# Key remainders of the third and fourth pair on VectorE, and the end of the next pair's token shift behind them

## The chip, the cores and the metric

The kernel runs on one core of one Trainium2 chip, as one program in one launch. The metric is the device time of one execution in microseconds. The median of three runs of the kernel before is 1435.37 us (1433.45 to 1438.01).

## The reference, cut to what matters

The program is one decoder block: 256 tokens of width 1024, two token mixers side by side (GLA and RWKV-7), gates that merge them, and a mixture of 32 experts. The change touches the RWKV-7 mixer and one of the projections into it.

```python
z = h @ w_in                                  # h: 256 x 1024, float32
prev = jnp.pad(z_rwkv, ((0, 0), (1, 0), (0, 0)))[:, :-1]
u = z_rwkv + mu * (prev - z_rwkv)             # the token shift
r, k, v, xw, xa, xg = _split(u, ...)
kk = (kf * k_k).reshape(hs)
kk = kk / jnp.maximum(jnp.sqrt(jnp.sum(kk * kk, axis=-1, keepdims=True)), 1e-12)
def step(state, inp):                         # per head, 64 x 64 state
    sa = jnp.einsum('bhij,bhj->bhi', state, a_t)
    state = state * w_t[:, :, None, :] + sa[..., None] * b_t[:, :, None, :] + v_t[..., None] * k_t[:, :, None, :]
    y_t = jnp.einsum('bhij,bhj->bhi', state, r_t)
```

The scan is computed in chunks of 64 tokens. Each chunk needs the inverse of a 64x64 unit triangular matrix for every head.

## The kernel before, in words

**Blocks and rounds.** Four rounds, `round_(it)`, each handle a "pair": four RWKV heads (256 columns) and one GLA head. While TensorE does the small products of round `it`, it also projects the weights of the next pair. A weight block is 1024x256 float32 and is named by kind and pair: `rk` (keys), `rr`, `rv`, `qk`, `gv`, `og`, then the gates `ga`, `gb`. The third pair's key block is `("rk", 2)`, the fourth's `("rk", 3)`. `STEPS` says how many eighths of a projection tile TensorE does at each named point of a round; `("rk", 2)` begins at the point `pt` of round 0, just behind the inversion, and `("rk", 3)` at `pt` of round 1.

**Splitting a block.** A projection is done in float32r with three products: high part of the weights by high part of the input, by low part of the input, and low part of the weights by high part of the input. ScalarE copies a block to its high part `w_hi` (L792). The remainder `w_lo`, block minus high part, takes four subtractions of 128x512, each with two operands in SBUF: on GpSimd (L714), or on VectorE (L1213) for the blocks listed in `VECTOR_SPLITS`. `await_lo` makes TensorE wait for the quarter that it needs.

**The inversion.** It goes by levels 2, 4, 8, 16, 32. At a level TensorE makes the product Z from N and T (L1938), ScalarE copies it to SBUF (L975), TensorE makes the next T (L1938) and the next G (L1948), and VectorE copies both under a mask (L1416, two instructions each). TensorE's next Z product waits for the two T copies. Between Z and T TensorE has some projection work, set by `STEPS`. The last level makes only G; then come the products Q and PT (L1976, L1985).

**What VectorE does between.** Behind the masked copies of each level, counted by `nth` from 0, VectorE takes three instructions of `shift_steps` (the next pair's token shift) while `nth < 4`, and one of `gla_products`. The token shift is twelve instructions: three differences (L1232, L1233), six blends (L1238), two scalings of the keys into `kk0` (L1246), and their squares `sq` (L1247). The squares raise `ksq_ready`. `key_sums` on TensorE (L1821) waits for that; it stands right behind the projection work of `pt`, ahead of the GLA scores and of the first state product.

**Order on GpSimd.** In round `it`: remainders of `og` of the next pair and of `rk` two pairs on, then `inverses_start` (two copies of `eye`, L673, which wait for the PT product), then the remainders of `rr`, `rv`, `qk`, and the ends of both mixers. Every engine executes in the order written; there is no scheduler.

Of the kernel before, what the change touches and what calls it, by code (L numbers as in the profile page):

```python
# [20 lines left out]
KD = D // P  # L21
# [42 lines left out]
)  # L64
VECTOR_SPLITS = (("rk", 0), ("rv", 0))


LAST_BANKS = (6, 1)
# [148 lines left out]
def bass_hybrid_gla_rwkv7_moe_block(  # L217
# [8 lines left out]
    with ExitStack() as ctx:  # L226
# [227 lines left out]
        def view(name, *shape):  # L454

            b = banks[bank_of[name]][:, :]
            if len(shape) == 2:
                return b[:, 0:shape[0] * shape[1]].rearrange("p (a b) -> p a b", a=shape[0])
            if len(shape) == 3:
                return b[:, 0:shape[0] * shape[1] * shape[2]].rearrange("p (a b c) -> p a b c", a=shape[0], b=shape[1])  # L460
            return b[:, 0:shape[0]]

        def await_filled(eng, name):
            eng.wait_ge(filled[bank_of[name]], nth_of[name] + 1)

        def await_drained(eng, name):
            eng.wait_ge(drained[bank_of[name]], nth_of[name] + 1)
# [23 lines left out]
        def await_lo(eng, n, k):  # L491

            if blocks[n] in VECTOR_SPLITS:
                eng.wait_ge(w_lo_by_vector, KD // 2 * VECTOR_SPLITS.index(blocks[n]) + k // 2 + 1)
            else:
                eng.wait_ge(w_lo_ready, KD // 2 * sum(b not in VECTOR_SPLITS for b in blocks[:n]) + k // 2 + 1)

        def w_parts(n):

            width = RANK if blocks[n][0] == "lr" else 256  # L500
            return w_hi[:, n % 2, :, 0:width], w_lo[:, n % WRING, :, 0:width], wring[:, n % WRING, :, 0:width]
# [144 lines left out]
        def _(pool):  # L646
# [59 lines left out]
            def split_lo(kind, it):  # L706

                if (kind, it) in VECTOR_SPLITS or (kind, it) not in block_index or block_index[(kind, it)] >= split_blocks:
                    return
# [430 lines left out]
        def _(dve):  # L1140
            steps = [0]

            def link(ins):

                steps[0] += 1
                ins.then_inc(dve_step, 1)
                dve.wait_ge(dve_step, steps[0])

            def drains(ins, name):
                ins.then_inc(drained[bank_of[name]], 1)  # L1150
                dve.wait_ge(drained[bank_of[name]], nth_of[name] + 1)
# [52 lines left out]
                        drains(ins, name)  # L1204
            bits_apart(range(2, 7))

            def split_lo(kind, it):

                n = block_index[(kind, it)]
                dve.wait_ge(w_hi_ready, n + 1)  # L1210
                hi, lo, slot = w_parts(n)
                for k in range(0, KD, 2):
                    dve.tensor_tensor(lo[:, k:k + 2, :], slot[:, k:k + 2, :], hi[:, k:k + 2, :].bitcast(F32),  # L1213
                                      ALU.subtract).then_inc(w_lo_by_vector, 1)

# [61 lines left out]
            def key_rstds(it):  # L1277

                await_drained(dve, ("ks", it))
                link(dve.tensor_scalar(roots[:, 8:16], roots[:, 8:16], 1e-12, None, ALU.max))  # L1280
                dve.reciprocal(roots[:, 8:16], roots[:, 8:16]).then_inc(key_rstd, 1)
# [86 lines left out]
            def gla_products(it):  # L1368

                par = it % 2  # L1370
                dve.wait_ge(gexp_ready, 6 * (it + 1))
                yield link(dve.tensor_tensor(gprod[0], gq[:, par, :], gtmp[0], ALU.mult))
                yield link(dve.tensor_tensor(gprod[1], gk[:, par, :], gtmp[1], ALU.mult))
                yield link(dve.tensor_tensor(gprod[3], gk[:, par, :], gtmp[3], ALU.mult))
                dve.tensor_tensor(gprod[2], gq[:, par, :], gtmp[2], ALU.mult).then_inc(gprep_ready, 1)
                yield dve.wait_ge(gprep_ready, it + 1)
                for j in range(2):
                    yield link(dve.tensor_tensor(og[:, par, j, :], og[:, par, j, :], dsh[:, 2 + 3 * j, :], ALU.mult))
                yield link(dve.memset(gsT, 0.0))

            def round_(it):
                n = it + 1 if it + 1 < ITERS else None

                def four(mask):
                    return mask.unsqueeze(1).broadcast_to([P, 4, CH])

                if it:
                    y_rstds(it - 1)
                dve.wait_ge(eye_ready, 2 * (it + 1))
                for kind, strict, incl in (("B", "N", "Mrb"), ("K", "Lak", "Mrk")):  # L1390
                    for hh in range(2):
                        name = ("L" + kind, it, hh)
                        i4 = slice(4 * hh, 4 * hh + 4)
                        await_filled(dve, name)
                        if kind == "B":
                            link(dve.copy_predicated(mats["G"][:, i4, :], four(up8[:, 0, :]), view(name, 4, 2, CH)[:, :, 0, :]))
                        if kind == "K" or hh == 0:
                            link(dve.tensor_tensor(mats[strict][:, i4, :], view(name, 4, 2, CH)[:, :, 0, :], four(below[:, :]), ALU.mult))
                        drains(dve.tensor_tensor(mats[incl][:, i4, :], view(name, 4, 2, CH)[:, :, 1, :], four(upto[:, :]),
                                                 ALU.mult), name)  # L1400
                name = ("LN", it)
                await_filled(dve, name)
                drains(dve.tensor_tensor(mats["N"][:, 4:8, :], view(name, 4, CH), four(below[:, :]), ALU.mult), name)
                for hh in range(2):
                    name = ("LL", it, hh)
                    await_filled(dve, name)
                    drains(dve.copy_predicated(mats["T"][:, 4 * hh:4 * hh + 4, :], four(low8[:, 0, :]), view(name, 4, CH)), name)
                products, moved = gla_products(it), shift_steps(n) if n else iter(())
                for _ in itertools.islice(products, 2):
                    pass  # L1410
                for lev, nth in zip(LEVELS[1:], range(len(LEVELS))):
                    for k, mask in (("T", low8), ("G", up8)):
                        for hh in range(2 if k == "G" or lev != LEVELS[-1] else 0):
                            name = (k, it, lev, hh)
                            await_filled(dve, name)
                            drains(dve.copy_predicated(mats[k][:, 4 * hh:4 * hh + 4, :], four(mask[:, nth + 1, :]),  # L1416
                                                       view(name, 4, CH)), name)
                    if nth < 4:
                        for _ in itertools.islice(moved, 3):
                            pass  # L1420
                        for _ in itertools.islice(products, 1):
                            pass
                await_drained(dve, ("Q", it))
                update(it, 0)
                for _ in products:
                    pass
                for _ in moved:
                    pass
                name = ("gs", it)
                await_filled(dve, name)  # L1430
                drains(dve.copy_predicated(gsT, upto8[:, :].unsqueeze(1).broadcast_to([P, NT, P]), view(name, 2, P)), name)
                state(it, 0)
                if n:
                    key_rstds(n)
                gla_state(it, 0)
                gla_state(it, 1)
                update(it, 1)
                gla_state(it, 2)
                if n:
                    modify(n)  # L1440
                    cumulate(n)
                state(it, 1)
                if n:
                    normalise(n)
                update(it, 2)
                await_drained(dve, ("ns", it))
                dve.reciprocal(roots[:, 16:18], roots[:, 16:18]).then_inc(gla_rstd, 1)
                halves_of = second_half(n) if n else iter(())
                for _ in itertools.islice(halves_of, 3):
                    pass  # L1450
                state(it, 2)
                for _ in itertools.islice(halves_of, 2):
                    pass
                update(it, 3)
                for _ in halves_of:
                    pass
                if n:
                    gla_decay(n)

            def y_rstds(it):  # L1460

                await_drained(dve, ("vs", it))
                dve.reciprocal(roots[:, 0:8], roots[:, 0:8]).then_inc(y_rstd, 1)
# [978 lines left out]
```

## Time and profile before

| | |
|---|---|
| Median of the runs | 1435.37 us |
| Profiled execution | 1438.42 us, of which the span is 1436.4 us |
| TensorE (PE) busy | 1298.2 us, 90% |
| VectorE (DVE) busy | 536.1 us, 37% |
| ScalarE (ACT) busy | 364.7 us, 25% |
| GpSimd (POOL) busy | 235.8 us, 16% |
| Mean DMA rate | 319 GB/s |

How to read it: the four rounds lie between about 100 and 400 us; in the profile's 40 slices of the span the DMA engines are lightly used until about 400 us, and close to full from there to the end, where the experts' weights come in. So the first part is set by the compute engines and the second by the transfers, and a busy share over the whole span says little of either. In the row of a timeline the first number is the start, the second the duration, and the bracket gives the idle time of that engine ahead of it and who ended it. Round 0 lies at about 100 to 178 us, round 1 at about 178 to 258 us.

### The profile page before, as it was taken

To read this page: it belongs to the slowest core of one execution; us is meant where nothing else is said; L and a number is where in the kernel's file an instruction comes from. 1 tells how busy PE (TensorE), PEld (TensorE's weight loads), DVE (VectorE), ACT (ScalarE), POOL (GpSimd) and SP (SyncE) were. 2 spreads that over 40 slices of the span, in tenths; PEclk is the share of its full clock that TensorE was granted. 3 is DMA by queue.
4 is the path that set the end of the run, shared out by engine and by line. 5 is a ranking of instruction groups with operands and counts; after the bars stand their busy time and mean duration, and the time that the engine had idled before them with its cause. 6 is when DMAs were issued, how large, how long until landed. Compare 5 with 4: busy or idle time off the path is not lost.

```text
span 1436.4 us, 24319 instructions
## 1 busy us (share of the span) xinstructions
PE 1298.2 (90%) x9977; PEld 721.8 (50%) x9977; DVE 536.1 (37%) x1059; ACT 364.7 (25%) x647; POOL 235.8 (16%) x202
## 2 busy tenths in 40 slices
PE   7978989999999999999889898889988998889986
PEld 7978878888899733333323332223333333323332
DVE  6757675755367513232212222123221322113223
ACT  4554746556454411010001100001000100001001
POOL 2773564637340100000000000000000000000000
PEclk9999999999999999999999999999999999999999
DMA  6532313222279899999999999999999999999994
GB/s 180 158 107 90 89 61 89 72 79 61 90 244 366 304 407 395 421 425 427 425 426 423 425 426 425 425 423 426 426 425 425 425 426 426 426 424 425 426 425 174
DMA packets 92283, 457.73 MB, mean 319 GB/s; under 512 B 7451, under 2 KB 57731, under 8 KB 59411
## 3 DMA queue, kind: packets, MB, share of 16 engines
q1 hardware_dynamic: 91984, 456.13, 78.9%
q8 instruction: 84, 1.38, 0.4%
q14 instruction: 20, 0.16, 0.0%
q10 hardware_dynamic: 195, 0.05, 0.0%
HBM read 455.12 MB, written 1.05 MB: 318 GB/s over the span
## 4 chain that ended last, share of the span: by engine, by line
DMA 44%; PE 42%; DVE 6%; ACT 3%; POOL 2%; issue 2%; SPq 0%; PEldq 0%; DVEq 0%; POOLq 0%; ACTq 0%
DMA w1s<-in_expert_w_dram 42%; PE pair L2297 14%; PE pair L1790 4%; PE bank L2340 4%; PE bank L1790 4%; POOL w_lo L714 2%; DVE mT L1416 1%; DMA wring<-in_w_in_dram 1%; PE bank L2260 1%; DMA wring<-in_w_out_dram 1%; ACT w_hi L792 1%; DVE u L1238 1%; PE bank L2293 1%; DVE u L1232 1%; PE pair L1938 1%
## 5 line engine op out<-in xcount | busy, mean ns | idle before, releaser
L2297 PE MATMUL pair<-w1s,xg 128*64 128x512 f32 x2048 | 479.5, 602 | 75.6 <-DMA w1s<-in_expert_w_dram 66.4
L2297 PEld LDWEIGHTS pair<-w1s,xg 128*64 128x64 f32 x2048 | 139.7, 137 | 353.6 <-issue 252.9
L2340 PE MATMUL bank<-w2s,actT 128*64 128x512 f32 x1024 | 226.7, 595 | 0.0
L714 POOL TENSOR_TENSOR w_lo<-wring,w_hi 128x512 fp32r<-128x512 f32 (+1 forms) x128 | 172.1, 1377 | 121.5 <-ACT w_hi L792 121.4
L1643 DVE TENSOR_SCALAR ehot<-headones,same 128x128 fp32r<-128x128 f32 x33 | 9.4, 286 | 391.5 <-PE pair L2297 391.5
L2340 PEld LDWEIGHTS bank<-w2s,actT 128*64 128x64 f32 x1024 | 70.8, 137 | 139.8 <-issue 139.8
L1098 ACT ACTIVATE work<-work 128x512 f32<-128x512 f32 x32 | 20.2, 632 | 451.7 <-DVE work L1664 451.7
L1689 DVE TENSOR_TENSOR xs<-xs,pair 128x512 f32<-128x512 f32 x126 | 80.7, 681 | 117.6 <-PE pair L2383 114.2
L1654 DVE SCALAR_TENSOR_TENSOR eo_lo<-bank,slot_gate,eo_hi 128x512 fp32r<-128x512 f32 x32 | 24.0, 750 | 188.6 <-ACT eo_hi L1107 188.6
L1107 ACT ACTIVATE eo_hi<-bank,slot_gate 128x512 fp32r<-128x512 f32 x32 | 22.0, 688 | 284.5 <-PE bank L2340 284.5
L1790 PE MATMUL pair<-hT_hi,w_hi 128*128 128x256 f32 x232 | 70.1, 302 | 4.1 <-DVE hT_lo L1198 4.1
L1790 PE MATMUL bank<-hT_hi,w_lo 128*128 128x256 f32 (+1 forms) x240 | 69.2, 288 | 4.6 <-POOL w_lo L714 4.6
L1790 PE MATMUL bank<-hT_hi,w_hi 128*128 128x256 f32 (+1 forms) x240 | 71.6, 298 | 0.0
L1790 PE MATMUL pair<-hT_hi,w_lo 128*128 128x256 f32 x232 | 67.3, 290 | 2.1 <-POOL w_lo L714 2.1
L1790 PE MATMUL bank<-hT_lo,w_hi 128*128 128x256 f32 (+1 forms) x240 | 67.5, 281 | 0.0
L1790 PE MATMUL pair<-hT_lo,w_hi 128*128 128x256 f32 x232 | 66.0, 284 | 0.0
L792 ACT ACTIVATE w_hi<-wring 128x2048 fp32r<-128x2048 f32 (+1 forms) x34 | 63.2, 1862 | 3.9 <-DMA wring<-in_w_in_dram 3.9
L2260 PE MATMUL bank<-sel,h_hi 128*128 128x256 f32 x136 | 38.1, 311 | 12.3 <-PE pair L2297 11.5
L1790 PEld LDWEIGHTS pair<-hT_hi,w_hi 128*128 128x128 f32 x232 | 45.1, 194 | 7.3 <-issue 6.2
L1790 PEld LDWEIGHTS bank<-hT_hi,w_lo 128*128 128x128 f32 (+1 forms) x240 | 44.9, 187 | 6.8 <-POOL w_lo L714 6.4
L2260 PEld LDWEIGHTS bank<-sel,h_hi 128*128 128x128 f32 x136 | 27.4, 202 | 40.0 <-issue 39.1
L1790 PEld LDWEIGHTS bank<-hT_hi,w_hi 128*128 128x128 f32 (+1 forms) x240 | 44.9, 187 | 3.7 <-issue 2.5
(511 smaller groups left out, 1963.3 us busy)
## 6 DMA issues: line engine op xcount, KB each, us to landing
w1s<-in_expert_w_dram SPq DMA_DIRECT2D x128, 2048.0 KB, 25.0
w2s<-in_expert_w_dram SPq DMA_DIRECT2D x124, 1024.0 KB, 23.2
wring<-in_w_in_dram SPq DMA_DIRECT2D x29, 1024.0 KB, 5.4
wring<-in_w_in_dram SPq DMA_DIRECT2D x8, 512.0 KB, 4.7
wring<-in_w_branch_a_dram SPq DMA_DIRECT2D x4, 1024.0 KB, 7.0
wring<-in_w_branch_b_dram SPq DMA_DIRECT2D x4, 1024.0 KB, 8.2
wring<-in_w_out_dram SPq DMA_DIRECT2D x4, 1024.0 KB, 8.5
w2s<-in_expert_w_dram SPq DMA_DIRECT2D x2, 2048.0 KB, 10.1
```

The costliest lines, as they stand in the source:

```text
L714: pool.tensor_tensor(lo[:, k:k + 2, :], slot[:, k:k + 2, :], hi[:, k:k + 2, :].bitcast(F32), ALU.subtract).then_inc(w_lo_ready, 1)
L792: act.activation(hi, slot, ACT.Copy).then_inc(w_hi_ready, 1)
L1098: act.activation(sgm, glu, ACT.Sigmoid, scale=1.702).then_inc(sgm_ready, 1)
L1107: act.activation(eo_hi[:, :], banks[5][:, :], ACT.Copy, scale=slot_gate[:, 0:1]).then_inc(eo_hi_ready, 1)
L1232: yield link(dve.tensor_tensor(u[:, r, :], zs[:, r, 0:T], zs[:, r, 1:T + 1], ALU.subtract))
L1238: ins = dve.scalar_tensor_tensor(out=dst, in0=dst, scalar=col(mu), in1=zs[:, n, 1:T + 1], op0=ALU.mult, op1=ALU.add)
L1654: dve.scalar_tensor_tensor(out=eo_lo[:, :], in0=banks[5][:, :], scalar=slot_gate[:, 0:1], in1=eo_hi[:, :].bitcast(F32), op0=ALU.mult, op1= ...
L1689: return dve.tensor_tensor(acc[:, n, 512 * h:512 * h + 512], acc[:, n, 512 * h:512 * h + 512], banks[bank + h][:, :], ALU.add)
L1790: last = pe.matmul(o, w[:, k, cols], h[:, k, :], start=first, stop=end_)
L2260: last = pe.matmul(o[:, k, :], h[:, tt, f0:2 * P * part + 2 * P:2], sel[:, tt, :, :].rearrange("p e s -> p (e s)"), start=(tt == 0 and h i ...
L2297: last = pe.matmul(banks[1 + j // 2][64 * (j % 2):64 * (j % 2) + 64, :], x[:, k, :], w1s[:, k, 512 * j:512 * j + 512], start=False, stop=( ...
L2340: last = pe.matmul(banks[5][64 * dh:64 * dh + 64, :], actT[:, 2 * q + b, 64 * half:64 * half + 64], w2[:, f, 512 * dh:512 * dh + 512], sta ...
```

## The change

The four subtractions of each of the blocks `("rk", 2)` and `("rk", 3)` move from GpSimd to VectorE. They are put behind the masked copies of `nth` 3 and `nth` 4 (levels 16 and 32), two instructions each, in rounds 0 and 1. At `nth` 3 they take the place of three instructions of the token shift. These, the two scalings and the squares of the next pair's keys, come now with the remainder of the generator, behind `update(it, 0)` and the clearing of `gsT`. Rounds 2 and 3 stay as they were.

```diff
-VECTOR_SPLITS = (("rk", 0), ("rv", 0))
+VECTOR_SPLITS = (("rk", 0), ("rv", 0), ("rk", 2), ("rk", 3))
...
-            def split_lo(kind, it):
+            def split_lo(kind, it, first=0, last=KD):
...
-                for k in range(0, KD, 2):
+                for k in range(first, last, 2):
...
-                    if nth < 4:
+                    if nth >= 3 and ("rk", it + 2) in VECTOR_SPLITS:
+                        split_lo("rk", it + 2, KD // 2 * (nth - 3), KD // 2 * (nth - 2))
+                    elif nth < 4:
                         for _ in itertools.islice(moved, 3):
                             pass
+                    if nth < 4:
                         for _ in itertools.islice(products, 1):
                             pass
```

VectorE in round 0, from the masked copies of level 16 on (`mG` is G, `kk`, `sq` are the end of the token shift, `Xs` is `update`, `gpart` is `gsT`, `og` is a step of the GLA products):

```order
 L1416 COPY_PREDICATED mG<-up,bank 128x256
-L1246 TENSOR_SCALAR kk<-u,pcol 128x256 x2
-L1247 TENSOR_TENSOR sq<-kk 128x512
+L1213 TENSOR_TENSOR w_lo<-wring,w_hi 128x512 x2
 L1378 TENSOR_TENSOR og<-og,dsh 128x256
 L1416 COPY_PREDICATED mG<-up,pair 128x256
 L1416 COPY_PREDICATED mG<-up,bank 128x256
+L1213 TENSOR_TENSOR w_lo<-wring,w_hi 128x512 x2
 L1359 COPY Xs<-Qs 64x2x128
 L1379 MEMSET gpart 128x256
+L1246 TENSOR_SCALAR kk<-u,pcol 128x256 x2
+L1247 TENSOR_TENSOR sq<-kk 128x512
```

Two subtractions stand where the keys' scalings and squares stood, two more ahead of `Xs`, and the three put-off instructions stand behind the clearing. Round 1 reads the same.

GpSimd from the start of round 0 to its `eye` copies (`w_lo` are remainders, `mT` and `mG` the `eye` copies of `inverses_start`):

```order
 L673 COPY mG<-eye 128x512
 L691 TENSOR_TENSOR bon<-bp,uv 128x512
-L714 TENSOR_TENSOR w_lo<-wring,w_hi 128x512 x16
+L714 TENSOR_TENSOR w_lo<-wring,w_hi 128x512 x12
 L673 COPY mT<-eye 128x512
 L673 COPY mG<-eye 128x512
```

The last four subtractions ahead of the copies are gone; in round 1 the group of eight becomes four.

## Rows read from the trace of the kernel before

**Rows 1.** Page, the chain that ended last, by engine.
```profile
DMA 44%; PE 42%; DVE 6%; ACT 3%; POOL 2%; issue 2%; SPq 0%; PEldq 0%; DVEq 0%; POOLq 0%; ACTq 0%
```
**Rows 2.** Waits of PE, 100:182, then 182:262: total us, times, longest.
```profile
PE pair L1938 <- DVE mT L1416: 3.1, 2, 2.8
...
PE pair L1938 <- DVE mT L1416: 3.8, 2, 2.4
```
**Rows 3.** Timeline of PE, round 0.
```profile
118.33 0.27 PE L1938 MATMUL pair<-mT,mN 64*64 64x64 f32 x2 [0.32 <-DVE mT L1416]
...
126.00 0.63 PE L1948 MATMUL bank<-mG,mZ 64*64 64x64 f32 x16
...
129.92 0.27 PE L1938 MATMUL pair<-mT,mN 64*64 64x64 f32 x2 [2.81 <-DVE mT L1416]
...
142.55 0.95 PE L1821 MATMUL bank<-headones,sq 128*128 128x2 f32 x8
```
**Rows 4.** Timeline of DVE, round 0.
```profile
123.66 3.69 DVE L1238 SCALAR_TENSOR_TENSOR u<-u,pcol,zs 128x256 f32<-128x256 f32 x3
127.39 1.37 DVE L1375 TENSOR_TENSOR chk<-gq,dsh 128x256 f32<-128x256 f32 x1
128.79 0.44 DVE L1416 COPY_PREDICATED mT<-low,pair 128x256 f32<-128x256 uint8 x1
...
130.70 0.49 DVE L1238 SCALAR_TENSOR_TENSOR u<-u,pcol,zs 128x256 f32<-128x256 f32 x1
...
138.66 0.44 DVE L1416 COPY_PREDICATED mG<-up,bank 128x256 f32<-128x256 uint8 x1
140.66 0.65 DVE L1359 COPY Xs<-Qs 64x256 f32<-64x256 f32 x1 [1.55 <-ACT Qs L978]
141.42 0.27 DVE L1379 MEMSET gpart<- 128x256 f32 x1
```
**Rows 5.** Timeline of POOL, rounds 0 and 1.
```profile
122.95 5.52 POOL L714 TENSOR_TENSOR w_lo<-wring,w_hi 128x512 fp32r<-128x512 f32 x4 [5.99 <-ACT w_hi L792]
...
141.10 0.68 POOL L673 COPY mG<-eye 128x512 f32<-128x512 f32 x1
141.74 4.96 POOL L714 TENSOR_TENSOR w_lo<-wring,w_hi 128x512 fp32r<-128x512 f32 x4
...
205.78 5.34 POOL L714 TENSOR_TENSOR w_lo<-wring,w_hi 128x512 fp32r<-128x512 f32 x4 [6.80 <-ACT w_hi L792]
...
223.67 4.96 POOL L714 TENSOR_TENSOR w_lo<-wring,w_hi 128x512 fp32r<-128x512 f32 x4 [2.18 <-ACT w_hi L792]
```
**Rows 6.** Timelines of DVE, then PE, round 1.
```profile
207.20 1.37 DVE L1238 SCALAR_TENSOR_TENSOR u<-u,pcol,zs 128x256 f32<-128x256 f32 x1
...
211.89 0.91 DVE L1416 COPY_PREDICATED mT<-low,pair 128x256 f32<-128x256 uint8 x2
...
221.13 0.27 DVE L1379 MEMSET gpart<- 128x256 f32 x1
...
213.02 0.69 PE L1938 MATMUL pair<-mT,mN 64*64 64x64 f32 x32 [2.40 <-DVE mT L1416]
...
222.27 0.95 PE L1821 MATMUL pair<-headones,sq 128*128 128x2 f32 x8
```
**Rows 7.** Lines 1213, 1246 and 1247 (ns min/median/max), and a timeline of DVE at 61 us.
```profile
L1213 DVE TENSOR_TENSOR w_lo<-wring,w_hi x8: 677/683/1762, 28.2 to 39.8; 128x512 fp32r<-128x512 f32 x8
...
L1246 DVE TENSOR_SCALAR kk<-u,pcol x8: 352/353/354, 58.6 to 292.1; 128x256 f32<-128x256 f32 x8
...
L1247 DVE TENSOR_TENSOR sq<-kk x4: 692/692/1665, 59.3 to 292.5; 128x512 f32<-128x512 f32 x4
...
61.03 2.55 DVE L1258 TENSOR_SCALAR km<-aa,pcol 128x256 f32<-128x256 f32 x2
```
**Rows 8.** Stretches: busy us of PE, PEld, DVE, ACT, POOL, granted clock, DMA share, GB/s.
```profile
210.00:220.00 10.00, 7.36 (x165) 6.82 (x161) 6.27 (x12) 0.99 (x3) 1.12 (x1) 0.83 0.01 3
330.00:340.00 10.00, 8.11 (x44) 7.91 (x44) 4.79 (x5) 7.47 (x13) 9.72 (x9) 0.68 0.19 65
```

## The prediction

> **What bounds the kernel now.** I read the chain of waits first. It lies 44% on DMA and 42% on TensorE, with 6% on VectorE [rows 1]. The DMA part is the experts' weights from about 400 us on; rounds 0 and 1, where the change is, lie before it, and there the chain is TensorE with pieces of VectorE. Their buffers are released only when both mixers are done, so I take a microsecond won or lost in a round to arrive at the end whole.
>
> Next I read TensorE's waits in the two rounds. In round 0 one wait for the masked T copies is 2.8 us long, in round 1 one is 2.4 us [rows 2]; the others of that kind are 1.4 us at most. Third, the timelines of the engines around both waits, to see why VectorE is late. In round 0 three blends take 3.69 us, 1.23 us each, and a product 1.37 us [rows 4]. The same blend takes 0.49 us at 130.70 [rows 4]. Between 122.95 and 128.47 GpSimd runs four subtractions [rows 5], and these are exactly the remainders of the third pair's keys. So VectorE isn't busy with work; it is held, about one GpSimd instruction (1.38 us) per instruction of its own. Its T copies start at 128.79 and TensorE idles 2.81 us up to 129.92 [rows 3, 4]. Round 1 repeats it with the fourth pair's keys: GpSimd runs from 205.78 for 5.34 us, a blend takes 1.37 us, the T copies start at 211.89, and TensorE idles 2.40 us [rows 5, 6].
>
> **What the change removes.** Four GpSimd subtractions in each round, and with them this hold. Round 0: from 123.66, three blends at 0.49 plus 0.03 between them and a product of about 0.45 end at 125.7 (as an estimate from the blend's row). TensorE's G products begin at 126.00, when its T product is issued, so T can be copied from about 126.2 and is done at 127.1 (two copies of 0.44). TensorE is through with G at 127.11, where its idle time now starts [rows 3]. What stays is a wait like that at 118.33, 0.32 us [rows 3], when VectorE was prompt. Gain 2.81 - 0.32 = 2.5 us. Round 1: from 207.20 the same four instructions end at about 209.1, and the two T copies (0.91 us) fit before TensorE goes idle at 210.62. Gain 2.40 - 0.32 = 2.1 us. Together 4.6 us. From the other side, the gain of a round is at least nothing (another engine could be late at the same point) and at most the whole waits, 5.2 us.
>
> **What it adds on VectorE.** Eight subtractions, at 0.68 us alone [rows 7]. The first two of a round (1.42 us with the gaps) take the place of two scalings and the squares, 2 x 0.35 + 0.69 = 1.4 us [rows 7], so level 32 sees no difference. The other two stand behind the last masked copy, which ends at 139.10, and are through at 140.5; the next instruction waits for Qs until 140.66, idle for 1.55 us [rows 4]. Cost nothing; if GpSimd's `eye` copies caught them it would be up to about 0.6 us. The blocks' high parts are long there (GpSimd started on them at 122.95 and 205.78). TensorE asks for the third and fourth quarter only after 141 us, so `await_lo` costs nothing; at worst one subtraction held to 1.76 us [rows 7] would make it 1.1 us.
>
> **What it puts off.** The scalings and squares now start behind the clearing, at 141.69. TensorE wants the squares at 142.55 [rows 3], and everything behind them in its queue waits too: the GLA scores, the first state product, the ranks of the next pair, with ScalarE's key root behind. Unheld, 2 x 0.35 + 0.69 and three gaps of 0.03 end at 143.2; with about 0.2 us to reach TensorE (T copies through at 129.70, TensorE at 129.92) that is a new wait of 0.8 us. But GpSimd's next remainders (`rr` of the third pair) start at 141.74 [rows 5], 0.02 us behind the first scaling, and run for 4.96 us. Held instructions show what then comes: a pair of scalings 2.55 us, 1.27 each, and squares 1.67 us [rows 7]. With the first scaling free and the others held: 0.35 + 1.27 + 1.67 + 0.06 = 3.35, end 145.1, wait 2.7 us. With all three held: 2.55 + 1.67 + 0.06 = 4.3, end 146.0, wait 3.65 us. I take 2.7, since the start times order the first two that way, and keep 0.8 and 3.65 as bounds.
>
> The Trainium skill ("SBUF — State Buffer", section "Who interferes with whom") says that a VectorE instruction with two SBUF inputs, or a scaling in its two-port form, and a GpSimd instruction that reads SBUF exclude each other, and that the one issued first keeps the port for its whole length. The trace agrees: 1.23 us for a blend of 0.49 us. It speaks against this change as much as for it. By it the second pair of subtractions could not hurt (`eye` copies start behind them), but the put-off scalings walk into a run of four GpSimd instructions; the sum by it would be the one I take.
>
> Round 1: the clearing ends at 221.40, and GpSimd starts its remainders only at 223.67 [rows 5, 6], as ScalarE makes that high part later. The three run free, end at 222.88, and TensorE, which wants them at 222.27 [rows 6], waits 0.8 us.
>
> **The clock.** Behind the 2.40 us of idle time in round 1 the granted clock fell: over 210 to 220 us its mean is 0.83 [rows 8]. Between its two levels, 2.4 and 1.2 GHz, that is 3.4 us at the lower one, and up to 1.7 us of TensorE's work lost. Behind the 2.81 us in round 0 nothing fell. From 330 to 340 us the mean is 0.68, at most 3.2 us lost, in a part that the change leaves alone [rows 8]. So of the two waits that the change takes away one cost 1.7 us, and the one of 2.7 us that it adds I charge with half of that: -1.7 + 0.85 = -0.85 us. Bounds: -1.7 (the fall goes, none comes) and +3.2 (one as long as that about 335 us comes in round 0).
>
> **Sum.** -2.5 - 2.1 + 2.7 + 0.8 - 0.85 = -1.95 us. On the profiled execution (1438.42, span 1436.4) that is 1436.5; it stands 3.05 us above the median of the runs, which I put down to such clock stretches. On the median it gives 1435.37 - 1.95 = 1433.4 us.
>
> **Rivals.**
> 1. *The put-off squares run free in both rounds.* For it: 0.02 us separates first scaling and GpSimd, and GpSimd needs its high part from ScalarE; a little delay there and all three slip through. Against: the copies at 141.10 run on to 141.78 and GpSimd goes on at once [rows 5]. -4.6 + 0.8 + 0.8 - 0.85 = -3.85, 1431.5 us.
> 2. *All three held, clock even.* For it: GpSimd's copy of `eye` is still running at 141.69. -4.6 + 3.65 + 0.8 = -0.15, 1435.2 us: the hold has only been moved from the T copies to the squares.
> 3. *Slower.* The new wait ahead of the key sums of round 0 brings the clock to its lower level for as long as about 335 us: -4.6 + 3.65 + 0.8 + 3.2 = +3.05, 1438.4 us. It decides from the point where this wait and what the clock costs behind it exceed 3.8 us together. For it: the wait would be longer than the 2.40 us behind which the clock fell in round 1. Against: behind 2.81 us in round 0 it didn't.
>
> That the change doesn't do what it says I exclude: GpSimd's instructions are gone from its queue.
>
> **How the numbers follow.** Forecast 50%, rival 1 18%, rival 2 20%, rival 3 12%. A difference of under 0.3%, 4.3 us, can't be told from none in this kernel. The forecast, with its range of 1431.5 to 1435.5, lies inside that; faster than 1431.1 needs rival 1 and a run of good clock, some two thirds of rival 1 and a few per cent of the forecast: 16%. Slower than 1439.7 needs rival 3 and more: 6%. The rest, 78%, is no difference. For the range I take 1430.5 (rival 1 with the clock's bound of -1.7) to 1437.5 (short of rival 3).
>
> **What would show it.** Right: blends in round 0 near 124 us at 0.49 us and not 1.23; TensorE's waits for T copies in both rounds at about 0.3 us; a new wait of TensorE for `sq` (L1821) of about 2.7 us in round 0, with scalings or squares at 1.3 and 1.7 us beside GpSimd's subtractions; one of about 0.8 us in round 1; subtractions on VectorE at 0.68 us. Wrong: T waits that stay (another engine is late, and the gain is nothing); no wait ahead of L1821 (rival 1); one of over 3.5 us (rival 2, and with a fallen clock behind it rival 3); rounds shortened by 4 us with an end that doesn't move, which would mean that the experts' part doesn't follow.

## The result and the profile after

The changed kernel takes 1439.38 us (median of 6 runs, 1438.55 to 1441.82), the kernel before 1435.14 us beside it (6 runs, 1433.45 to 1438.01). The ratio is 1.0025, with a 95% interval of 1.0014 to 1.0036: slower by 3.6 us. The forecast was 1433.4 us with a range up to 1437.5. Direction and range were both missed; what came is rival 3 (+3.05 us by its sum), whose mechanism holds, and in whose sum two errors nearly cancel, as the part on the prediction shows. The prediction also held that a difference of under 0.3% can't be told from none; this one is 0.25%, and its interval leaves out 1.

The profiled execution of the changed kernel took 1438.55 us, of which the span is 1436.8 us. That is 0.4 us more in the span than before, so the two profiles side by side hide most of the difference: the one is 3.3 us above the median of its kernel, the other the fastest of its six runs. They must be read by stages. TensorE's waits of the changed kernel in round 0 (100 to 182 us) and in round 1 (182 to 262 us), as total, count and longest; they answer to [rows 2]:

```profile
PE bank L1824 <- DVE sq L1247: 3.4, 1, 3.4
...
PE pair L1941 <- DVE mT L1416: 0.6, 2, 0.3
...
PE pair L1941 <- DVE mT L1416: 1.7, 2, 1.4
...
PE pair L1824 <- DVE sq L1247: 0.5, 1, 0.5
```

The first two lines are of round 0, the last two of round 1. The waits of 2.8 and 2.4 us for the masked T copies are gone (the 1.4 us in round 1 is the second wait of that kind, which stood there before too), and new ones stand ahead of the key sums (L1824 here, L1821 before). VectorE's timeline in round 0, answering to [rows 4]:

```profile
123.72 1.53 DVE L1238 SCALAR_TENSOR_TENSOR u<-u,pcol,zs 128x256 f32<-128x256 f32 x3
125.28 0.42 DVE L1375 TENSOR_TENSOR chk<-gq,dsh 128x256 f32<-128x256 f32 x1
126.33 0.45 DVE L1416 COPY_PREDICATED mT<-low,pair 128x256 f32<-128x256 uint8 x1 [0.62 <-PE pair L1941]
...
133.11 1.29 DVE L1213 TENSOR_TENSOR w_lo<-wring,w_hi 128x512 fp32r<-128x512 f32 x2
...
136.69 1.29 DVE L1213 TENSOR_TENSOR w_lo<-wring,w_hi 128x512 fp32r<-128x512 f32 x2
138.13 0.71 DVE L1359 COPY Xs<-Qs 64x256 f32<-64x256 f32 x1 [0.15 <-ACT Qs L978]
138.97 0.27 DVE L1379 MEMSET gpart<- 128x256 f32 x1
139.27 2.71 DVE L1246 TENSOR_SCALAR kk<-u,pcol 128x256 f32<-128x256 f32 x2
142.02 1.63 DVE L1247 TENSOR_TENSOR sq<-kk 128x512 f32<-128x512 f32 x1
```

Three blends now take 1.53 us instead of 3.69, and VectorE waits for TensorE ahead of the T copies instead of the other way round. The four subtractions cost 1.29 us a pair and leave 0.15 us of idle time ahead of Xs. But the two scalings take 2.71 us instead of 0.74 and the squares 1.63 instead of 0.69. GpSimd at that time, answering to [rows 5]:

```profile
138.09 0.61 POOL L673 COPY mT<-eye 128x512 f32<-128x512 f32 x1 [21.08 <-PE pair L1988]
138.64 0.68 POOL L673 COPY mG<-eye 128x512 f32<-128x512 f32 x1
139.29 5.49 POOL L714 TENSOR_TENSOR w_lo<-wring,w_hi 128x512 fp32r<-128x512 f32 x4
```

The first scaling starts at 139.27, while the copy of `mG` still runs to 139.32; four subtractions follow without a gap. All three of VectorE's instructions are held: they run two to four times as long as alone. TensorE in round 0, and then the stretches around it with the granted clock as third number from the end:

```profile
139.99 0.28 PE L1793 MATMUL pair<-hT_hi,w_lo 128*128 128x256 f32 x1
143.71 1.05 PE L1824 MATMUL bank<-headones,sq 128*128 128x2 f32 x8 [3.45 <-DVE sq L1247]
...
148.59 2.07 PE L1813 MATMUL bank<-ul,g 128*128 128x256 f32 x4
```
```profile
140.00:150.00 10.00, 6.55 (x44) 4.93 (x43) 4.69 (x7) 1.83 (x3) 4.78 (x4) 0.77 0.01 3
150.00:160.00 10.00, 9.87 (x63) 7.52 (x62) 1.62 (x5) 3.04 (x8) 0.00 (x0) 0.72 0.00 0
330.00:340.00 10.00, 8.05 (x140) 7.51 (x139) 7.80 (x8) 9.85 (x18) 9.72 (x8) 1.00 0.36 107
```

TensorE idles 3.45 us, and behind that its clock goes to the lower level, half of the upper one: (1 - 0.77) x 20 + (1 - 0.72) x 20 = 10.2 us at 1.2 GHz. The four products at 148.59 take 2.07 us; in the kernel before they took 1.13:

```profile
145.88 1.13 PE L1810 MATMUL bank<-ul,g 128*128 128x256 f32 x4
```

The starts of TensorE's stages, read from both timelines, tell where the time went:

| stage on TensorE | before, us | after, us | difference |
|---|---|---|---|
| first transpose of round 0 | 100.99 | 101.02 | +0.03 |
| product Q of round 0 | 138.77 | 136.32 | -2.45 |
| key sums in round 0 | 142.55 | 143.71 | +1.16 |
| first transpose of round 1 | 177.78 | 183.66 | +5.88 |
| product Q of round 1 | 218.49 | 220.81 | +2.32 |
| key sums in round 1 | 222.27 | 225.29 | +3.02 |
| sums over ScalarE's squares of y, round 2 | 333.39 | 336.48 | +3.09 |
| first transpose of round 3 | 334.94 | 337.40 | +2.46 |
| product Q of round 3 | 373.60 | 374.01 | +0.41 |
| first product of the output projection | 454.10 | 454.65 | +0.55 |

In round 0 the T wait gives 2.5 us, the wait for the squares takes 3.6, and from the key sums to the end of the round 4.7 us more are lost, at the lower clock. Round 1 gives 3.6 us up to Q: 2.1 of the T wait, and some 1.5 of the clock that fell behind it in the profile of before [rows 8]; its wait for the squares takes 0.7 of that back. So +3.1 us stand at the sums of round 2, near the measured +3.6. The last 2.7 us come back behind that point, where the profile of before has its second stretch at the lower clock (it begins behind a wait of 1.9 us that ends at 333.39, [rows 8]) and this one has 1.00. That stretch comes and goes with the execution. Of the eleven traces of all kernels here in which that wait isn't filled, seven have a fall behind it, of 3.4 to 6.8 us, and four have none, this one among them. The fall in round 1 isn't of that sort: each of the three traces that hold the wait of 2.4 us (before, and below round 0 alone and the put-off alone) has 3.4 us at the lower level right behind it. The stretch in round 0 of the changed kernel is in all three traces with the wait of 3.45 us, as the experiments show.

### The profile page after: what moved, and what is told of

It is laid out like the page before. It is cut to its first block, busy times and chain, and to the rows that moved or that the text cites. A ratio compares the mean times of both kernels' runs of the same rounds, so it can differ in the third digit from the quotient of the medians.

```text
span 1436.8 us, 24321 instructions
## 1 busy us (share of the span) xinstructions
PE 1298.8 (90%) x9977; PEld 721.4 (50%) x9977; DVE 540.2 (38%) x1067; ACT 364.7 (25%) x647; POOL 224.4 (16%) x194
## 4 chain that ended last, share of the span: by engine, by line
DMA 44%; PE 42%; DVE 6%; ACT 3%; issue 2%; POOL 2%; SPq 0%; PEldq 0%; DVEq 0%; POOLq 0%; ACTq 0%
DMA w1s<-in_expert_w_dram 42%; PE pair L2300 14%; PE pair L1793 4%; PE bank L2343 4%; PE bank L1793 4%; POOL w_lo L714 2%; DVE mT L1416 1%; DMA wring<-in_w_in_dram 1%; PE bank L2263 1%; ACT w_hi L792 1%; DMA wring<-in_w_out_dram 1%; PE pair L1941 1%; PE bank L1941 1%; PE bank L2296 1%; DVE u L1232 1%
## 5 line engine op out<-in xcount | busy, mean ns | idle before, releaser
L714 POOL TENSOR_TENSOR w_lo<-wring,w_hi 128x512 fp32r<-128x512 f32 (+1 forms) x120 | 160.5, 1370 | 118.9 <-ACT w_hi L792 118.7
```

The lines of the kernel that those rows point to most:

```text
L714: pool.tensor_tensor(lo[:, k:k + 2, :], slot[:, k:k + 2, :], hi[:, k:k + 2, :].bitcast(F32), ALU.subtract).then_inc(w_lo_ready, 1)
```

## The experiments

Each kernel was timed in five rounds beside the kernel before. Theory A: the loss is the put-off scalings and squares of round 0, held by GpSimd's next remainders, and the lower clock behind TensorE's wait for them. Its rivals, B to D, are named in the expectations; they are other than the numbered ones of the prediction.

**Round 0 alone, round 1 alone.** The edits in the list of blocks, each from the changed kernel:

```diff
-VECTOR_SPLITS = (("rk", 0), ("rv", 0), ("rk", 2), ("rk", 3))
+VECTOR_SPLITS = (("rk", 0), ("rv", 0), ("rk", 2))
...
+VECTOR_SPLITS = (("rk", 0), ("rv", 0), ("rk", 3))
```

> The change in round 0 alone (third pair's remainders on VectorE, shift put off there). Theory A (the loss is the put-off squares of round 0, held by GpSimd, and the lower clock behind them): in round 0 the T wait falls by 2.5 us, a wait of about 3.4 us for sq appears and about 10 us at half clock follow it, 4.7 us; the kernel comes out as slow as the whole change or slower, near 1440 us. Rival B (the loss lies in round 1 or in the experts' part): near 1433 us, faster than before by about 2 us.

> The change in round 1 alone. Theory A: T wait of round 1 from 2.4 to 0.3 us, new wait for sq 0.5 to 0.8 us, no subtraction of GpSimd beside it, so no clock fall: 1433 to 1434 us, 1.5 us faster than before. Rival B: slower than before, near 1439 us.

Round 0 alone: 1443.67 us, ratio 1.0057 (1.0040 to 1.0075). Round 1 alone: 1433.76 us, ratio 0.9985 (0.9974 to 0.9995). The stretches of the first of these, as above:

```profile
140.00:150.00 10.00, 7.10 (x42) 5.14 (x42) 3.91 (x6) 2.26 (x4) 3.96 (x3) 0.71 0.01 2
150.00:160.00 10.00, 9.87 (x69) 7.97 (x69) 2.34 (x7) 3.04 (x9) 0.00 (x0) 0.78 0.00 0
```

Again 10.2 us at the lower level. So the loss lies in round 0, and the same edit one round later is a gain of 2 us: there GpSimd starts its remainders 2.2 us later against the clearing, and the scalings and squares run free. Their rows and GpSimd's in round 1 alone:

```profile
217.82 0.74 DVE L1246 TENSOR_SCALAR kk<-u,pcol 128x256 f32<-128x256 f32 x2
218.60 0.69 DVE L1247 TENSOR_TENSOR sq<-kk 128x512 f32<-128x512 f32 x1
220.06 4.94 POOL L714 TENSOR_TENSOR w_lo<-wring,w_hi 128x512 fp32r<-128x512 f32 x4 [2.18 <-ACT w_hi L792]
```

Rival B is out. The two together (+8.2 and -2.2 us) would make +6.0, and the whole change is +3.6. The trace of round 0 alone has more falls of the clock than that of the whole change: 3.4 us behind the T wait of round 1, and 6.8 us at the end of round 2 (means of 0.87 and 0.72 over ten microseconds). The granted clock of all its runs points the same way: in the mean it is 0.9842 in the six of them, 0.9897 in the 29 of the kernel before beside it, and 0.9877 in the six of the whole change. As an estimate from the first two, round 0 alone has 0.0055 x 2 x 1435 = 16 us more at the lower level than the kernel before, 7.9 us lost at most; with -2.5 of the T wait and +3.6 of the wait for the squares that is +9.0, measured +8.2. So its loss is the clock for the greater part. Why its clock falls more often than that of the whole change no run shows.

Round 1 alone keeps the T wait of round 0, 2.80 us long, and here the clock fell behind it, where it had not in the profile of before; it also fell for 3.4 us in round 1, 3 us behind a wait of 0.54 us for the squares. The two stretches:

```profile
130.00:140.00 10.00, 9.29 (x213) 8.65 (x215) 5.71 (x13) 3.37 (x6) 0.00 (x0) 0.83 0.15 35
220.00:230.00 10.00, 10.00 (x80) 7.67 (x79) 1.29 (x4) 6.04 (x11) 4.94 (x4) 0.83 0.25 87
```

**The put-off alone, and the remainders alone.** Of the kernel before, with only the put-off:

```diff
-                    if nth < 4:
+                    if nth < (3 if it < 2 else 4):
                         for _ in itertools.islice(moved, 3):
                             pass
+                    if nth < 4:
                         for _ in itertools.islice(products, 1):
```

> The kernel before with the put-off alone: in rounds 0 and 1 the scalings and squares come behind the clearing, and GpSimd keeps all remainders. Theory A (held squares and the clock behind them make the loss): T waits stay at 2.8 and 2.4 us, a wait for sq of about 3.4 us appears in round 0 with a fallen clock behind it, about 0.5 us in round 1: 1435.5 + 3.4 + 4.7 + 0.5 = 1444 us. Rival B (the loss comes with the subtractions on VectorE): 1436 us.

Of the changed kernel, with the token shift left in its place:

```diff
                         split_lo("rk", it + 2, KD // 2 * (nth - 3), KD // 2 * (nth - 2))
-                    elif nth < 4:
+                    if nth < 4:
```

> The remainders on VectorE as in the change, but the token shift's end kept where it was, ahead of them at... nth 3 (subtractions first, then the three instructions). Theory A: no wait for sq, T waits of both rounds at 0.3 us, a wait of about 0.5 us at level 32 in each: gain 2.5 + 2.1 - 1.0 = 3.6 us, 1431.5 us, and fewer clock falls. Rival B (subtractions on VectorE are what costs): no faster than before, 1435 us or more.

The put-off alone: 1445.05 us, ratio 1.0069 (1.0052 to 1.0086), slower by 9.9 us by the ratio. Its waits in round 0 and the stretches behind them:

```profile
PE bank L1822 <- DVE sq L1247: 3.4, 1, 3.4
PE pair L1939 <- DVE mT L1416: 3.1, 2, 2.8
```
```profile
140.00:150.00 10.00, 6.55 (x53) 6.02 (x48) 5.67 (x6) 2.66 (x6) 6.69 (x6) 0.76 0.18 61
150.00:160.00 10.00, 10.00 (x46) 7.44 (x44) 0.66 (x3) 4.30 (x8) 0.00 (x0) 0.56 0.01 2
```

The remainders alone: 1432.70 us, ratio 0.9977 (0.9967 to 0.9986), faster by 3.3 us. Its first two waits in round 0 are these; the one for `mG` at level 32 is what the full slot behind level 16 costs, and there is none for the squares:

```profile
PE bank L1941 <- DVE mT L1416: 1.0, 2, 0.7
PE bank L1979 <- DVE mG L1416: 0.8, 1, 0.8
```

So the change consists of a good half and a bad one, whose parts add up only roughly (-3.3 and +9.9 us against +3.6): the put-off alone has 13.6 us at the lower level in these stretches, the whole change 10.2, and 3.4 more behind the T wait of round 1, which it keeps. Subtractions on VectorE aren't what costs.

**The same order, with GpSimd kept away.** Of the changed kernel, on GpSimd ahead of the remainders of `rr`:

```diff
+                if it + 2 < ITERS:
+                    pool.wait_ge(ksq_ready, it + 2)
                 for kind in ("rr", "rv", "qk"):
                     split_lo(kind, it + 2)
```

> The whole change, but GpSimd's next remainders (rr) wait until the squares are done, in rounds 0 and 1. Theory A (hold by GpSimd): scalings 0.35 and squares 0.69 us, wait for sq about 0.8 us in both rounds, no clock fall behind it: -4.6 + 1.4 = -3.2, 1432 us. Rival C (putting the squares off costs whoever runs beside): the wait stays near 3.4 us and the time near 1439 us.

1432.75 us, ratio 0.9980 (0.9968 to 0.9992). VectorE's and then GpSimd's timeline in round 0, and TensorE's wait there:

```profile
138.13 0.27 DVE L1381 MEMSET gpart<- 128x256 f32 x1
138.44 0.75 DVE L1248 TENSOR_SCALAR kk<-u,pcol 128x256 f32<-128x256 f32 x2
139.22 0.69 DVE L1249 TENSOR_TENSOR sq<-kk 128x512 f32<-128x512 f32 x1
```
```profile
137.81 0.68 POOL L673 COPY mG<-eye 128x512 f32<-128x512 f32 x1
140.00 4.93 POOL L714 TENSOR_TENSOR w_lo<-wring,w_hi 128x512 fp32r<-128x512 f32 x4 [1.50 <-DVE sq L1249]
```
```profile
PE bank L1826 <- DVE sq L1249: 0.5, 1, 0.5
```

VectorE does the same in the same order, and what was 4.34 us is 1.44. The wait is 0.5 us instead of 3.45, and the clock stays at 1.00 through round 0. The put-off by itself costs a wait of half a microsecond a round; the hold makes the rest. Rival C is out.

**Wait and clock apart.** Of the changed kernel, products on TensorE that nothing uses, ahead of the wait for the squares of the next pair's keys (`it` is 1 and 2 there, in rounds 0 and 1; the products go to the bank of the key sums and are overwritten):

```diff
             def key_sums(it):
+                if it in (1, 2):
+                    begin(("ks", it))
+                    for _ in range(32 if it == 1 else 6):
+                        pe.matmul(view(("ks", it), P), ident[:, :], ident[:, :], start=True, stop=True)
                 pe.wait_ge(ksq_ready, it + 1)
```

> The whole change, with 32 products of the identity by itself on TensorE ahead of the wait for the squares of round 0 and 6 in round 1; they are added work and are overwritten. Theory A, clock part: the wait of 3.4 us stays in time but is filled, the granted clock stays 1.00 from 140 to 160 us, and 4.7 us come back: 1434.7 us. Rival D (the clock would have fallen elsewhere, or the fall costs nothing since VectorE and ScalarE set the pace): 1439 us.

1441.58 us, ratio 1.0042 (1.0028 to 1.0057): no gain but a loss. I had taken 0.11 us for one product; in float32 each leaves two records of that, and 32 took 7.3 us where the wait is 3.45. The clock did stay at 1.00 from 140 to 160 us. So the kernel was run again with 15 and 2:

> As the filled kernel, with 15 products in round 0 and 2 in round 1. There 32 products took 7.0 us (0.22 us each), twice the wait, so that 3.5 us and 0.9 us were added. Theory A, clock part: now the products end with the wait, the clock stays 1.00 from 140 to 160 us, and the time is that of the whole change less 4 to 4.7 us: 1435 us; from the overfilled 1441.6 us, less 4.4, 1437 us. Rival D (the fall costs nothing): 1439 us.

1435.78 us, ratio 0.9995 (0.9986 to 1.0004), against 1.0025 for the whole change: 4.3 us less, by the two intervals 2.3 to 6.3. Its TensorE in round 0, and the stretches:

```profile
138.24 3.51 PE L1841 MATMUL bank<-ident 128*128 128x128 f32 x30
141.86 1.05 PE L1844 MATMUL bank<-headones,sq 128*128 128x2 f32 x8
```
```profile
140.00:150.00 10.00, 9.89 (x84) 8.26 (x82) 2.88 (x6) 4.76 (x10) 2.93 (x2) 1.00 0.01 2
150.00:160.00 10.00, 9.87 (x101) 8.67 (x101) 7.83 (x12) 3.17 (x4) 3.82 (x3) 1.00 0.40 107
```

The squares come as late in the round as in the changed kernel, TensorE gets no useful work done meanwhile, and still most of 4.7 us is back. Rival D is out for this place.

**A better place for the remainders.** Of the changed kernel:

```diff
-                    if nth >= 3 and ("rk", it + 2) in VECTOR_SPLITS:
-                        split_lo("rk", it + 2, KD // 2 * (nth - 3), KD // 2 * (nth - 2))
-                    elif nth < 4:
+                    if nth >= 2 and ("rk", it + 2) in VECTOR_SPLITS:
+                        split_lo("rk", it + 2, *((0, 2), (2, 4), (4, KD))[nth - 2])
+                    if nth < 4:
```

> Remainders on VectorE in both rounds, one subtraction behind level 8, one behind level 16 (each with the token shift left in place), two behind level 32. Theory A: each fits the idle time of about 1 us that VectorE has there, the wait of 0.8 us at level 32 of the kernel before this one goes: 1431.5 us, the fastest so far. Rival B: 1433 us or more.

1429.06 us (8 runs), ratio 0.9955 (0.9940 to 0.9970). VectorE in round 0:

```profile
127.12 0.69 DVE L1213 TENSOR_TENSOR w_lo<-wring,w_hi 128x512 fp32r<-128x512 f32 x1
127.73 0.48 DVE L1238 SCALAR_TENSOR_TENSOR u<-u,pcol,zs 128x256 f32<-128x256 f32 x1
128.24 1.01 DVE L1238 SCALAR_TENSOR_TENSOR uv<-uv,pcol,zs 128x256 f32<-128x256 f32 x2
129.28 0.42 DVE L1378 TENSOR_TENSOR og<-og,dsh 128x256 f32<-128x256 f32 x1
129.74 0.45 DVE L1416 COPY_PREDICATED mT<-low,bank 128x256 f32<-128x256 uint8 x1
```

One subtraction and the gap behind it take the idle time of 0.98 us that stood ahead of these T copies in the changed kernel. The wait of 0.8 us for `mG` at level 32, which the remainders alone had in both rounds, is 0.2 us here. This kernel is faster than both kernels and was timed again below. Against the remainders alone it has the lower ratio by 0.0022, 3.2 us, with intervals that just touch; TensorE's waits for T and `mG` in the two rounds are 1.4 us shorter in total, and the rest isn't explained.

**Filling a second wait.** In round 2 TensorE waits 1.9 us for ScalarE's squares of y, and in seven of eleven traces the clock falls behind it. The wait, in the spread kernel:

```profile
PE bank L1824 <- ACT ysd L1014: 1.9, 1, 1.9
```

Products as above, ahead of the sums of round 2, in the spread kernel:

> The last one, with 16 products of the identity by itself on TensorE ahead of the sums of round 2, where it waits 1.9 us for ScalarE's squares of y. Theory A, clock part: in most traces so far the granted clock falls behind that wait for 3 to 7 us; filled, it stays, and 1.5 to 2 us come back: 1429.5 us. Rival D: no different from the last one.

> The spread kernel with 8 products ahead of the sums of round 2 (1.8 us, the length of the wait of 1.9 us there) in place of 16. Theory A, clock part: 1.6 us less than with 16, 1428.7 us or less, with no fall of the clock between 320 and 350 us; against the spread kernel itself 1 to 2 us less. Rival D: the same as the spread kernel.

> The spread kernel again, beside the one with 8 products on the same chip: 1429 us, as before; its traces show whether the clock falls behind the wait of round 2 (it did in the first, 0.89 and 0.94 over 20 us).

With 16 products 1430.34 us, ratio 0.9962 (0.9947 to 0.9977); with 8, 1428.07 us, ratio 0.9942 (0.9928 to 0.9955); the spread kernel again 1430.99 us, ratio 0.9958 (0.9945 to 0.9972). The stretch behind the wait, in the spread kernel's first trace and in its second:

```profile
320.00:330.00 10.00, 8.05 (x131) 7.51 (x130) 7.29 (x7) 9.23 (x17) 9.72 (x8) 0.89 0.35 107
```
```profile
320.00:330.00 10.00, 8.06 (x140) 7.54 (x139) 7.11 (x7) 9.84 (x18) 9.72 (x8) 1.00 0.35 107
```

The same kernel with the same wait has a fall in one execution and none in the other. With the products the clock is 1.00 there in both traces. The intervals with and without the products overlap. The kernel with 8 and the spread kernel were timed beside each other, five runs each: four of the five with products are faster than all five without, and the mean granted clock is 0.991 against 0.989. That points to a gain of about 2 us, but with so few runs it stays open. The gain of the spread kernel over the kernel before stands in both measurements.

## Why the prediction was wrong, by its steps

- *The hold goes, T waits fall to about 0.3 us, gain 2.5 and 2.1 us.* Right. Q of round 0 comes 2.5 us earlier against the start of the round; the two T waits of round 1 in this line of the profile went from 3.8 to 1.7 us, 2.1 less.
- *Eight subtractions at 0.68 us, hidden.* Right: 1.29 us a pair, 0.15 us of idle time left ahead of Xs.
- *The put-off squares: wait of 2.7 us in round 0, bounds 0.8 and 3.65.* Mis-sized: 3.45 us. The step that failed is the one that let the first scaling through because its start was 0.02 us ahead of GpSimd's subtraction. GpSimd's copy of `mG` was still running at that moment in the trace of before too [rows 5]; rival 2 had named it. The first instruction was held by the copy, or by the subtraction that followed it at once; the trace doesn't part the two. This makes 0.75 us (3.45 against 2.7).
- *Round 1: wait of 0.8 us.* 0.5 us, and the instructions run free, as forecast. In both rounds TensorE started under 0.1 us behind the squares, not the 0.2 us that was booked.
- *The clock, -0.85 us in the mean, bound +3.2.* This is the step that turned the sign. Measured, 4.7 us were lost at the lower level behind the new wait in the trace, and filling the wait gave 4.3 us back. The reasoning had priced a wait by the two T waits, one of which cost 1.7 us at most, and had halved that; but behind the new wait, longer than both, TensorE ran 10.2 us at the lower level, three times as long as behind the T wait of round 1. Why so much longer no run shows. The other half of this term was about right: -1.7 us for the fall in round 1 that goes with its T wait, some -1.5 by the table. With the squares' waits at their measured length but this term as forecast, the sum would have stayed at some -1.2 us.
- *Sum.* With the measured terms of round 0, -2.5 + 3.6 + 4.7 = +5.8 us, and of round 1, -2.1 - 1.5 + 0.7 = -2.9 us, it is +2.9 us; measured +3.6, interval +2.0 to +5.2. The clock's part is +3.2 us where -0.85 was forecast.
- *Rival 3* had the mechanism, the place and the condition (wait and clock together over 3.8 us; they were 8.3). That its sum of +3.05 lies close to the measured +3.6 is in part luck. It charged 3.2 us for the clock in round 0, where 4.7 were lost, and left out what comes back in round 1, some 1.5 us; the two nearly cancel. It got 12%, held down by a wait of 2.81 us that had not lowered the clock in one execution; in the trace of round 1 alone the same wait did. The bound of +3.2 for the clock leaves out the same 1.7 us that the forecast had put in. Rival 1's -0.85 has a slip of that kind too: it holds a charge for the long wait, which by its own condition isn't there.

The Trainium skill ("SBUF — State Buffer", section "Who interferes with whom") has the one issued first keep the shared port pair for its whole length. The trace agrees in that every scaling and the squares took about the time of one GpSimd instruction (1.37 us) or somewhat more, 1.36 and 1.63 us. The start times of the trace didn't tell who was first: the first scaling has a start 0.02 us ahead of GpSimd's subtraction and was held all the same. In these rows what counted was whether GpSimd's row had a gap at all, as it has with the gate and in round 1, where the same three instructions took 1.4 us.

## What to carry to other kernels

An instruction that is put off is priced by who runs beside it at its new time, not by its duration alone; if the other engine has a row of instructions without gaps there, take every one as held. Where TensorE waits behind it, count the lower clock too: here it cost 4.7 us behind a wait that took 3.6. And take the size of a change from the median of the runs and its place from the starts of the stages, since a single profile may hold stretches at the lower clock that belong to that execution only. Before such a stretch is called chance, look for it in the other traces with the same wait: one of the two here was chance, the other was not.

## What the runs showed of the hardware

- A wait of TensorE of 3.45 us was followed by 10.2 us at 1.2 GHz in the traces of the changed kernel and of round 0 alone, and by more where only the put-off was made (13.6 us within 140 to 160). With products that do nothing in the same time the granted clock stayed at 1.00.
- The wait of 1.9 us in round 2 was followed by a fall in one execution of the spread kernel and not in another. The wait of 2.8 us in round 0, the same in three kernels, was followed by one in one trace of three, the wait of 2.4 us in round 1 in three of three. One fall came 3 us behind a wait of 0.54 us (round 1 alone).
- Behind that wait of 1.9 us the fall lasted 3.4 us in some traces and 6.8 us in others; the length of the wait alone doesn't give the length of the fall.
- Beside GpSimd's subtractions of 128x512, back to back at 1.37 us, VectorE's scalings of 128x256 took 1.36 us each (0.35 alone) and its squares of 128x512 took 1.63 us (0.69 alone). GpSimd's four took 5.49 us beside them and 4.93 alone.
- A product of 128x128 by 128x128 in float32 takes 0.22 us on TensorE, in two records: 15 of them 3.51 us, 32 of them 7.31 us, (7.31 - 3.51) / 17 for one.
